# Final norm and store moved from a last stage into the loop over expert blocks

### What does this kernel compute?

```python
def _expert_dispatch(xf, experts, weights, w1, w3, w2):
    ...
    def run(args):
        xb, e = args
        return (jax.nn.silu(xb @ w1[e]) * (xb @ w3[e])) @ w2[e]

    yb = lax.map(run, (xin, blk_e)).reshape(rows, D)
    contrib = yb[dest] * weights.reshape(-1)[order][:, None].astype(yb.dtype)
    return jnp.zeros((N, D), yb.dtype).at[tok_of_assign].add(contrib)

def _block(x, c, pos, s0, attend, lb, ...):
    ...
    x = x + gt2 * _moe(h, w_group, b_group, w_er, b_er, w1, w3, w2)
    return x, k, v, ki, s_T

def _final(x, c, g, w, b):
    sh, sc = _ada(c, w, b, 2)
    return _rmsnorm(x, g) * (1.0 + sc) + sh
```

### What does the change do?

The stage `combine` is given up. In the expert stage GpSimd now, for each block: issues the add; waits for the store of the block before last; gathers the gate; waits for the add to land and gathers the same rows back from `yslot`; gathers the tokens of the block after next; and, when VectorE has finished them, scatters them to `y_prompt`. ScalarE squares the gathered rows and takes the root, between its Silus; VectorE does the rest of the norm, ahead of its write of the next Y. There is one buffer for the gathered rows and one for the finished ones. Each row of a token with two blocks is thus finished and written twice, and the later write is the one that stays. Slots of samples and empty slots take row p of the prompt (p is the partition) by the index `final`, which the routing stage works out with five more small operations. The 64 sample rows are done as one tile after the last block.

```diff
         stages = [modulation, front, prompt_attention, sample_attention, hgrn,
-                  project_out, route, experts, combine]
+                  project_out, route, experts]
         for stage in stages:
             stage(k)
             k.next_stage()
...
+    final, prompt, oh_row = ar.view(R_FI, NP, dt=I32), new(NP), new(NP)
...
+            ch.step(ts(prompt, slots[:, 0, :], float(SEQ), None, ALU.is_lt))
+            ch.mark(tt(prompt, prompt, slots[:, 3, :], ALU.mult))
+            ch.step(ts(oh_row, slots[:, 0, :], k.small[:, 9:10], None, ALU.subtract))
+            ch.step(tt(prompt, prompt, oh_row, ALU.mult))
+            ch.mark(ts(final, prompt, k.small[:, 9:10], None, ALU.add))
             ch.step(ve.scalar_tensor_tensor(slots[:, 3, :], slots[:, 3, :], negp, slots[:, 0, :], ALU.mult, ALU.add))
             ch.step(ts(to, slots[:, 3, :], negp, None, ALU.subtract))
...
+            sp.wait_ge(s["end"], 1)
+            for dst, col in ((sc_s, 7), (sh_s, 6)):
+                sp.dma_start(dst, mod[1:1 + DB, col * D:(col + 1) * D].unsqueeze(1).broadcast_to([DB, DS, D])).then_inc(s["ns"], 16)
+            sp.wait_ge(s["yo"], count * 16)
+            sp.dma_start(x_s, tile_rows(t["yslot"], NT - 1)).then_inc(s["xs"], 16)
+            sp.wait_ge(s["so"], 1)
+            sp.dma_start(y_sample, out_s).then_inc(s["os"], 16)
+            sp.wait_ge(s["os"], 16)
...
-            def spread(n):
+            def gated(n):
+                po.indirect_dma_start(G, None, gates, bass.IndirectOffsetOnAxis(ap=mrows[:, n % NP:n % NP + 1], axis=0)).then_inc(s["gt"], 16)
+
+            def added(n):
+
+                po.indirect_dma_start(t["yslot"], bass.IndirectOffsetOnAxis(ap=to[:, n:n + 1], axis=0), Y[n % 2], None, compute_op=ALU.add).then_inc(s["yo"], 16)
+
+            def regathered(n):
+
+                po.wait_ge(s["yo"], 16 * (n + 1))
                 if n:
-                    po.wait_ge(s["yc"], n)
-                po.indirect_dma_start(G, None, gates, bass.IndirectOffsetOnAxis(ap=mrows[:, n % NP:n % NP + 1], axis=0)).then_inc(s["gt"], 16)
-                if n:
-                    if n >= 2:
-                        po.wait_ge(s["yo"], 16 * (n - 1))
-                    po.indirect_dma_start(t["yslot"], bass.IndirectOffsetOnAxis(ap=to[:, n - 1:n], axis=0), Y[(n - 1) % 2], None, compute_op=ALU.add).then_inc(s["yo"], 16)
+                    po.wait_ge(s["fc"], n * STEPS + STEPS)
+                po.indirect_dma_start(rows, None, t["yslot"][0:SEQ, :], bass.IndirectOffsetOnAxis(ap=final[:, n:n + 1], axis=0)).then_inc(s["f"], 16)
+
+            def written(n):
+
+                po.wait_ge(s["od"], 16 * (n + 1))
+                po.sem_inc(s["st"], 1)
+
+            def stored(n):
+
+                po.wait_ge(s["fo"], n + 1)
+                po.indirect_dma_start(y_prompt, bass.IndirectOffsetOnAxis(ap=final[:, n:n + 1], axis=0), out, None).then_inc(s["od"], 16)
 
             def rest(n):
 
                 if n <= NP:
                     with po.If(count + 1 > n):
-                        tokens(n)
-                        spread(n)
+                        po.wait_ge(s["yc"], n)
+                        added(n - 1)
+                        written(n - 2)
+                        gated(n)
+                        regathered(n - 1)
+                        with po.If(count > n + 1):
+                            tokens(n + 2)
+                        stored(n - 1)
                         rest(n + 1)
 
+            po.sem_inc(s["st"], 1)
             tokens(0)
-            sc, sh, g = combine_inputs(k)
-            ahead = scale_shift_parts(k, (g, t["final_g"].rearrange("(o n) -> o n", o=1)), [(sc, 7), (sh, 6)])
-            assert len(ahead) < SURE
-            for n in range(SURE + 1):
-                if n < SURE:
-                    tokens(n + 1)
-                if 2 <= n < 2 + len(ahead):
-                    po.dma_start(*ahead[n - 2]).then_inc(s["next"], 16)
-                spread(n)
-            rest(SURE + 1)
-            po.wait_ge(s["next"], 16 * len(ahead))
-            po.wait_ge(s["yo"], count * 16)
+            gated(0)
+            tokens(1)
+            for dst, src in ((sc, mod[0:1, 7 * D:8 * D]), (sh, mod[0:1, 6 * D:7 * D]), (fg, t["final_g"].rearrange("(o n) -> o n", o=1))):
+                po.dma_start(dst, src.broadcast_to([P, D])).then_inc(s["next"], 16)
+            tokens(2)
+            for n in range(1, SURE):
+                po.wait_ge(s["yc"], n)
+                added(n - 1)
+                if n >= 2:
+                    written(n - 2)
+                gated(n)
+                regathered(n - 1)
+                tokens(n + 2)
+                stored(n - 1)
+            rest(SURE)
+            po.wait_ge(s["od"], count * 16)
             po.wait_ge(s["gt"], count * 16 + 16)
...
                 if not (isinstance(n, int) and n == 0):
                     act.wait_ge(s["h"], 2 * n)
                 act.activation(sg, ps[:, 2, :], ACT.Silu).then_inc(s["sg"], 1)
-
-            loops(act, body)
+                if not (isinstance(n, int) and n == 0):
+                    spreads(n)
+
+            def squares(d, src, r):
+                act.activation(junk[0:r], src[:, 0:D // 2], ACT.Square, accum_out=sums[0:r, 0:1]).then_inc(s["sqa"], 1)
+                act.wait_ge(s["sqa"], d)
+                act.activation(junk[0:r], src[:, D // 2:D], ACT.Square, accum_out=sums[0:r, 1:2]).then_inc(s["sqb"], 1)
+                act.wait_ge(s["ms"], d)
+                act.activation(sd[0:r], ms[0:r], ACT.Sqrt).then_inc(s["sd"], 1)
+
+            def spreads(d):
+                act.wait_ge(s["f"], d * 16)
+                squares(d, rows, P)
+
+            count = loops(act, body)
+            spreads(count)
+            act.wait_ge(s["xs"], 16)
+            squares(count + 1, x_s, NS)
 
         @block.vector
         def _(ve):
...
                     ve.wait_ge(s["ht"], 2 * n + half + 1)
                     ve.tensor_copy(hT[:, 2 * half:2 * half + 2, :].rearrange("p a b -> p (a b)"), ps[:, (4, 7)[half], 0:256]).then_inc(s["htc"], 1)
                 columns(n + 1, 1 - b)
+                if isinstance(n, int) and n == 1:
+                    ve.wait_ge(s["next"], 48)
+                    ve.scalar_tensor_tensor(sc, sc, 1.0, fg, ALU.add, ALU.mult).then_inc(s["scale"], 1)
+                    ve.wait_ge(s["scale"], 1)
+                if not (isinstance(n, int) and n == 0):
+                    finish(n)
                 ve.wait_ge(s["y"], n + 1)
                 if not first:
                     ve.wait_ge(s["yo"], (n - 1) * 16)
                 ve.wait_ge(s["gt"], n * 16 + 16)
                 ve.scalar_tensor_tensor(Y[b], ps[:, 5:7, :].rearrange("p a b -> p (a b)"), wslot[:, bass.ds(n, 1)] if not isinstance(n, int) else wslot[:, n:n + 1], G, ALU.mult, ALU.mult).then_inc(s["yc"], 1)
 
+            def normed(d, x, scale, to, r):
+
+                def step(j, ins):
+                    ins.then_inc(s["fc"], 1)
+                    ve.wait_ge(s["fc"], d * STEPS + j)
+
+                ve.wait_ge(s["sqb"], d)
+                step(1, ve.tensor_scalar(ms[0:r], sums[0:r, 0:1], sums[0:r, 1:2], 1.0 / D, ALU.add, ALU.mult))
+                ve.tensor_scalar(ms[0:r], ms[0:r], EPS, None, ALU.add).then_inc(s["ms"], 1)
+                ve.wait_ge(s["sd"], d)
+                step(2, ve.reciprocal(rs[0:r], sd[0:r]))
+                step(3, ve.tensor_tensor(tm[0:r], rs[0:r], rs[0:r], ALU.mult))
+                step(4, ve.tensor_tensor(tm[0:r], tm[0:r], ms[0:r], ALU.mult))
+                step(5, ve.tensor_scalar(tm[0:r], tm[0:r], -0.5, 1.5, ALU.mult, ALU.add))
+                step(6, ve.tensor_tensor(rs[0:r], rs[0:r], tm[0:r], ALU.mult))
+                ve.scalar_tensor_tensor(to, x, rs[0:r], scale, ALU.mult, ALU.mult).then_inc(s["fc"], 1)
+
+            def finish(d):
+
+                ve.wait_ge(s["st"], d)
+                normed(d, rows, sc, out, P)
+                ve.wait_ge(s["fc"], d * STEPS + STEPS)
+                ve.tensor_tensor(out, out, sh, ALU.add).then_inc(s["fo"], 1)
+
+            ve.sem_inc(s["fc"], STEPS)
             columns(0, 0)
             ve.wait_ge(s["gt"], 16)
-            loops(ve, body)
...
+            ve.sem_inc(s["end"], 1)
+            ve.wait_ge(s["ns"], 32)
+            ve.scalar_tensor_tensor(sc_s, sc_s, 1.0, fg[0:NS], ALU.add, ALU.mult).then_inc(s["scale"], 1)
+            finish(count)
+            ve.wait_ge(s["scale"], 2)
+            normed(count + 1, x_s, sc_s, out_s, NS)
+            ve.wait_ge(s["fc"], count * STEPS + 2 * STEPS)
+            ve.tensor_tensor(out_s, out_s, sh_s, ALU.add).then_inc(s["so"], 1)
+
 
```

More of the change, by code:

```diff
@@ L2131 @@
 R_W1, R_W2, R_D1, R_D2, R_BE, R_TOK, R_CH, R_LOW, R_NU, R_LG = (O_RT + n for n in (0, 16, 32, 48, 64, 96, 128, 160, 200, 208))
-R_WS, R_TO, R_MR, RT_END = (O_RT + n for n in (400, 432, 464, 496))
+R_WS, R_TO, R_MR, R_FI, RT_END = (O_RT + n for n in (400, 432, 464, 496, 528))
 assert A_TOT // HP + 2 * NE <= 2 * NP + 2
```

(35 more changed lines are left out.)

### What did one profiled run look like?

How to read it: one execution, slowest core, us unless ns; L and a number is a source line. 1 busy time by engine, 2 the same in 40 slices (tenths; PEclk the granted TensorE clock), 3 DMA queues, 4 the chain that set the end, 5 groups by cost and what they waited for, 6 DMA issues and landing times. The chain is left out here.

```text
span 1764.3 us, 22028 instructions
## 1 busy us (share of the span) xinstructions
PE 1551.3 (88%) x8178; PEld 808.5 (46%) x8179; DVE 833.1 (47%) x1932; ACT 377.9 (21%) x784; POOL 205.0 (12%) x176
## 2 busy tenths in 40 slices
PE   5998899999999899989979999815999999999960
PEld 3764434556544477745436635512333333333320
DVE  2233479999999654442216717761111111111116
ACT  5013342321011344522234522200000000000002
POOL 0001001100000000010041600100111111111113
PEclk9999999999999999989989999956999999999985
DMA  9112113524333400073636265409799999999825
GB/s 353 50 54 79 49 48 133 179 70 152 112 133 129 190 1 1 1 289 125 253 115 219 88 184 195 157 16 395 269 360 357 363 347 347 352 344 325 299 60 202
DMA packets 132991, 326.29 MB, mean 185 GB/s; under 512 B 15489, under 2 KB 26009, under 8 KB 130330
## 3 DMA queue, kind: packets, MB, share of 16 engines
q1 hardware_dynamic: 116714, 241.95, 38.9%
q0 software_dynamic: 16176, 82.98, 14.2%
HBM read 281.93 MB, written 42.97 MB: 184 GB/s over the span
## 5 line engine op out<-in xcount | busy, mean ns | idle before, releaser
L2673 PE MATMUL banks<-arena 128*64 x1008 | 439.7, 596 | 5.3 <-issue 2.6
L2674 PE MATMUL banks<-arena 128*64 128x512 f32 x1008 | 439.8, 596 | 0.0
L1209 PE MATMUL banks<-arena 128*128 128x512 f32 (+2 forms) x896 | 346.2, 544 | 0.9 <-ACT arena L1338 0.9
L2673 PEld LDWEIGHTS banks<-arena 128*64 128x64 f32 x1008 | 136.8, 137 | 283.1 <-issue 283.1
L1495 DVE TENSOR_SCALAR_CACHE_REDUCE arena<-arena 128x384 uint8<-128x384 f32 (+3 forms) x224 | 246.0, 1141 | 3.4
L1209 PEld LDWEIGHTS banks<-arena 128*128 128x128 f32 x896 | 168.4, 191 | 167.2 <-issue 120.8
L2742 DVE TENSOR_TENSOR arena<-arena,banks 128x256 f32<-128x256 f32 x42 | 15.8, 418 | 264.0 <-PE banks L2674 264.0
L2674 PEld LDWEIGHTS banks<-arena 128*64 128x64 f32 x1008 | 136.8, 137 | 0.0
L2724 ACT ACTIVATE arena<-banks 128x512 f32<-128x512 f32 x21 | 12.5, 597 | 466.0 <-PE banks L2674 466.0
L2753 DVE SCALAR_TENSOR_TENSOR arena<-banks,arena 128x1024 f32<-128x1024 f32 x21 | 27.0, 1284 | 129.5 <-PE banks L2674 129.5
L1764 DVE CUSTOM_DVE_ANT_0 arena<-banks,arena 128x512 f32<-128x512 f32 (+3 forms) x96 | 51.5, 575 | 77.2 <-PE banks L1699 77.1
(11 more groups left out here) (414 smaller groups left out, 1901.2 us busy)
## 6 DMA issues: line engine op xcount, KB each, us to landing
arena<-in_w SPq DMA_DIRECT2D x63, 2048.0 KB, 12.6
arena<-in_ada_w SPq DMA_DIRECT2D x12, 2048.0 KB, 8.4
arena<-in_w_in SPq DMA_DIRECT2D x6, 2048.0 KB, 8.4
arena<-in_ada_final_w SPq DMA_DIRECT2D x4, 2048.0 KB, 8.0
arena<-in_x_prompt SPq DMA_DIRECT2D x4, 1024.0 KB, 8.3
arena<-in_x_prompt SPq DMA_DIRECT2D x8, 512.0 KB, 4.0
tmp_yslot<-arena POOLq DMA_DIRECT2D x8, 512.0 KB, 5.0
tmp_h<-arena POOLq DMA_DIRECT2D x8, 512.0 KB, 2.9
```

The source lines that it names most:

```text
L1209: ins = pe.matmul(ps[0:m, ring[n] % 2, 0:cols], lhs(a), rhs(a), start=(a == 0), stop=(a == KD - 1))
L2673: pe.matmul(ps[0:HP, bank, :], x[:, 0:HP], Wt[:, bass.ds(at, 1), off:off + width].rearrange("p o a -> p (o a)"), **kw)
L2674: return pe.matmul(ps[HP:P, bank, :], x[:, HP:P], Wt[:, u, off:off + width], **kw)
```

### How fast was the old version?

| what | value |
|---|---|
| median of the runs | 1770.3 us |
| profiled execution | 1766.12 us, span 1764.3 us |
| expert blocks, 1500 to 1600 us | PE busy 99.36 of 100 us, granted clock 1.00, DMA share 1.01, 340 GB/s |
| last stage, 1722 to the end, 42.3 us | PE idle, DVE busy 28.57 us, DMA share 0.55 |
| the add to `yslot`, issue to landing, 21 blocks | 6.2 / 10.3 / 11.1 us (min / median / max; the last block's is the 6.2) |
| last stage, a tile's squares on ScalarE (L2802), mean | 1.055 us, and 0.186 us to read the sum |
| last stage, a tile's shift on VectorE (L2830) | 0.98 and 1.18 us in the first two pieces of the chain |

### What was predicted before the run?

Each block takes the longer of TensorE's 23.2 us and a new serial loop of some 28 us: +96 us over 20 blocks, less 24 us at the tail, +72 us in sum, so 1840 us, range 1775 to 1900.

### Did it help?

The kernel now needs 1.1% more time.

The changed kernel took 1786.6 us (median of 13 runs, 1778.5 to 1793.9) against 1768.3 us of the kernel before on the same chips: 1.0107 of its time, 95% interval 1.0088 to 1.0127. It is 18 us slower; the forecast was 72 us slower. One run of the kernel before, at 6689.2 us, stands apart from its other twelve (1763.1 to 1771.2) and is left out of the ratio. The profiled execution has a span of 1786.9 us against 1764.3, so 22.6 us more.

What follows compares the result with a forecast made beforehand.

Steps and rivals of the forecast that it cites:

- TensorE's 23.2: Expert stage before the change: TensorE sets the pace, 23.2 us per block, read from nine blocks.
- a shorter end: After the last block: no barrier, nine loads or stores; some 33 us in place of 57.8, -24 us.
- the ring: Expert stage: Y, add, gather back, squares, norm, next Y cannot overlap; some 28 us per block, 4.8 over, 20 times: +96 us.
- The two transfers: Expert stage, GpSimd's DMA: add to the output rows taken as 10 us, gather back as 8.5 us.
- a full microsecond: Expert stage, GpSimd: issue gap of 1 us between the add's landing and the gather back.
- The arithmetic: Expert stage, ScalarE and VectorE: root's table load, small operations, scale, squares and shift; with hand-overs 7 us.
- a ring of about 21 us with unloaded transfers: Expert stage: loop hides under TensorE's block, only the tail's gain is left, 1746 us; chance of faster 0.12.
- DMA queues that were full already: Expert stage: the added 1 MB per block on full queues speaks against transfers near the unloaded add's 6.2 us.

### Why the forecast had the right sign and three to four times the size

**What set the result.** The forecast was +72 us: a new serial loop of 28 us per block against TensorE's 23.2, for 20 blocks, less the gain of a shorter end. In the changed kernel each block of the expert stage is one closed ring: VectorE writes Y, GpSimd adds it to the output rows in DRAM, gathers the rows back, ScalarE squares them, VectorE normalises and shifts, GpSimd stores, and only then come the next add and the next Y. That ring is 25.0 us long on average, the block of the kernel before 22.9. In the profiled executions twenty blocks lost 42.8 us, the shorter end gave 24.0 back, and the first block began 3.7 us later, of which the change owns about 1 us; the medians rose by 18 us. The proof is the run that cuts the ring in both engines and keeps every transfer and every operation: it took 1738.4 us, 48 less than the changed kernel and 28 less than the kernel before, with a block of 22.7 us.

**The step that failed: the ring's length of 28 us, charged to all 20 blocks.** The forecast named the ring and its parts rightly, and put 28.1 us against a block of 23.2, so 4.8 us for each of 20 blocks, +96 us. The trace has 25.0 against 22.9, so 2.1 us each, +42.8 us. Part by part, in us per block (means over the 21 blocks of the changed kernel, between the starts of GpSimd's issues and of ScalarE's squares):

| part of the ring | forecast | measured |
|---|---|---|
| add, from its issue to the gather's issue | 11.0 | 9.5 |
| gather back, issue to the squares | 8.5 | 7.4 |
| squares, root, norm, scale, shift, hand-overs | 7.0 | 6.8 |
| hand-over to the next add, with the store's issue or Y in it | 1.6 | 1.3 |
| ring | 28.1 | 25.0 |
| block of the kernel before | 23.2 | 22.9 |

Each part of the ring is off by little, and all in one direction. The two transfers make 2.6 of the 3.1 us. They were taken from landing times under the load of the kernel before (10.5 us for the add, 8.6 for another gather) and lowered only to 10 and 8.5, where the changed kernel has about 9.2 and 7.4; besides, a full microsecond was put between the add's landing and the gather, where the trace shows 0.3. The arithmetic was right to 0.2 us.

Nor did all 20 blocks pay. The first 18 took 25.7 us on average. The last two took 18.9 and 20.1: with the weight loads over, the gather followed its add after 6.4 and 6.7 us instead of 10.0 (mean of the first 18), and the ring was shorter than TensorE's block. The forecast knew this case, a ring of about 21 us with unloaded transfers (its own terms give 22.0), as the way to a faster kernel; it came true at the end only.

**Why 11% in the ring became a factor of more than two.** What counts is not the ring but what it has over TensorE's block: 4.8 in the forecast, 2.1 in the trace. A term that is the small difference of two large ones carries the errors of both. The range of 1775 to 1900 us allowed for this; the central value did not.

**The end of the kernel was right.** Giving up the last stage, with its barrier and its nine loads and stores, was to take 57.8 us from the last Y to the end down to some 33, and that stretch measured 33.8. The 33 were given as a whole, without parts, so only the whole is confirmed. The 24 us are a real gain, and with the ring cut the kernel keeps them.

**Added traffic was not the limit.** The forecast argued from DMA queues that were full already. They were busy (share 1.01 before), but not the limit: with the ring cut the same transfers ran at 381 GB/s (1350 to 1640 us) instead of 353 in the changed kernel, the weight loads landed 25 us after issue instead of 12.4 in the kernel before, and TensorE waited for none of them. Conversely, 2.6 us of work put into the ring without a byte of traffic made the kernel 30 us slower. What traffic does is lengthen the transfers within the ring: the last two blocks speak for it, and so does the last add of the kernel before (6.2 us to landing against a median of 10.3). That was read off and not varied by itself; how much of that is the weight loads and how much the added megabyte, no run separates. The Trainium skill ("DMA: Bandwidth & Descriptors", section "Queues, rings and completion order") says that each DMA engine takes turns between the queues it has work for, packet by packet; the trace agrees in so far as the adds of GpSimd's queue still landed in 8.9 us (median) while the loads of the other queue took twice their time.

**Two links, each enough.** VectorE's order (norm before Y) and GpSimd's order (store before the next add) each close the ring. With VectorE's alone reversed the block stayed at 25.05 us and the kernel took 1797.0 us; with GpSimd's alone, 24.8 us and 1772.2 us; only both together freed it (22.7 us and 1738.4 us). The Trainium skill ("DMA: Bandwidth & Descriptors", section "Anatomy of one DMA — SWDGE (gpsimd) path") says that DMA engines wait for no semaphore and that any wait is served by the issuing sequencer before it dispatches. That is what the run with VectorE's order reversed shows: Y's gate has nothing to do with the norm, yet Y waited 129.1 us in 300 for it, since its gather stood behind the waits in GpSimd's program.

**Left out of the sum.** The five new operations of the routing stage cost about 1 us, which the forecast did not count. Its 23.2 us for a block was read from nine blocks, in three of which TensorE waited 1.4 to 1.8 us for gathered tokens; the other blocks took 22.5 to 23.0 us. The change also gathers the tokens a block earlier, and with the ring cut the 20 blocks took 4.7 us less than before: a gain that the forecast did not see.

### What carries over to other kernels?

When a change feeds a block's result through DRAM and back into the same loop, follow the ring through the program order of every engine that issues part of it, add up its length, and compare it with the block; if the ring is longer, let the tail of one block run behind the head of the next in all of these engines, for one reversed order is not enough. If ring and block are within some 20%, give the difference its own range, since an error of a tenth in the ring can double or halve the loss. Price the ring's transfers by the traffic that runs beside them at the time: here the same ring took 25.7 us beside the weight loads and 18.9 to 20.1 us after them. A DMA share near 1 does not say that more bytes will cost time: look whether anybody waits for the loads and how long before their use they land.

### What did the runs show of the hardware?

- The kernel with the ring cut moved 381 GB/s on average from 1350 to 1640 us, at a DMA share of 1.04, and TensorE was busy 99 us in 100; the kernel before, with a share of 1.01 to 1.04, moved 340 to 361 GB/s. The share alone did not show that room.
- The table load of ScalarE for the root took 1.28 us. It stands in the ring where the root follows the squares at once; with the ring cut it is done while ScalarE waits for VectorE's mean, and VectorE waits 0.27 us for the root instead of 1.04.
- Work added to the ring did not lengthen it one for one: 2.6 us gave 1.4 us per block, while both transfers landed about 0.6 us sooner at 333 instead of 353 GB/s.
- An add of 128 rows of 4 KB into DRAM, issue to the next gather's issue, took 10.0 us on average beside the weight loads and 6.4 to 6.7 us after the last of them.
